# Decoder trunk on eight cores: six of eight column blocks of the gate maps as seven half products in place of eight

**Trace summary.** How to read it: one execution, slowest core, us unless ns; L and a number is a source line. 1 busy time by engine, 2 the same in 40 slices (tenths; PEclk the granted TensorE clock), 3 DMA queues, 4 the chain that set the end, 5 groups by cost and what they waited for, 6 DMA issues and landing times.

```text
span 935.8 us, 16674 instructions; the slowest of 8 cores (934.7 to 935.8 us)
## 1 busy us (share of the span) xinstructions
PE 898.7 (96%) x5162; PEld 480.8 (51%) x5162; DVE 645.7 (69%) x901; ACT 430.2 (46%) x779; POOL 77.3 (8%) x115
## 2 busy tenths in 40 slices
PE   2899999999999999999999999999999999999996
PEld 1457868476877544444444444444444444444443
DVE  4797145588688646564557869695959796888857
ACT  4686257645577522222223362525343484434253
POOL 2121020100200111101000000000000000000000
PEclk9999999999999999999999999999999999999999
DMA  8984322220604598899849577575756666595914
GB/s 239 324 249 68 46 49 44 49 38 2 68 17 64 80 180 177 174 156 158 236 134 277 95 113 158 91 158 91 156 92 140 109 121 127 102 227 87 238 47 158
DMA packets 47941, 120.20 MB, mean 128 GB/s; under 512 B 22896, under 2 KB 22896, under 8 KB 41712
## 3 DMA queue, kind: packets, MB, share of 16 engines
q0 software_dynamic: 19328, 69.83, 45.0%
q1 hardware_dynamic: 28528, 49.29, 16.8%
HBM read 151.20 MB, written 16.78 MB: 179 GB/s over the span
## 4 chain that ended last, share of the span: by engine, by line
PE 89%; ACT 3%; issue 3%; DVE 2%; DMA 2%; DVEq 0%; SPq 0%; ACTq 0%; POOLq 0%
PE psf L533 23%; PE psf L788 20%; PE psf L841 18%; PE psf L577 8%; PE psf L581 6%; PE psf L588 3%; PE psf L798 3%; PE psf L611 1%; PE psf L659 1%; DMA arena<-w_in 1%; DMA arena<-xh 1%; PE psf L725 1%; ACT arena L912 1%; PE psf L653 1%; PE psf L673 1%
## 5 line engine op out<-in xcount | busy, mean ns | idle before, releaser
L533 PE MATMUL psf<-arena 128*128 128x512 bf16 x1024 | 221.7, 379 | 0.0
L788 PE MATMUL psf<-arena 128*128 128x512 bf16 x896 | 194.8, 379 | 0.7 <-ACT psf L1029 0.7
L841 PE MATMUL psf<-arena 128*128 128x512 bf16 x784 | 170.4, 379 | 0.0
L533 PEld LDWEIGHTS psf<-arena 128*128 128x128 bf16 x1024 | 100.0, 98 | 119.9
L788 PEld LDWEIGHTS psf<-arena 128*128 128x128 bf16 x896 | 87.5, 98 | 106.8 <-issue 1.6
L1304 DVE SCALAR_TENSOR_TENSOR arena<-psf,arena 128x512 f32<-128x512 f32 x184 | 128.5, 746 | 9.7 <-PE psf L798 5.8
L841 PEld LDWEIGHTS psf<-arena 128*128 128x128 bf16 x784 | 76.7, 98 | 92.5
L577 PE MATMUL psf<-arena 128*128 128x512 bf16 (+1 forms) x480 | 113.8, 378 | 4.3 <-DMA arena<-w_in 3.7
L1029 ACT ACTIVATE psf<-psf 128x512 f32<-128x512 f32 x60 | 33.3, 592 | 138.2 <-PE psf L788 93.8
L1270 DVE TENSOR_TENSOR arena<-psf,arena 128x512 f32<-128x512 f32 x64 | 44.0, 691 | 73.1 <-PE psf L533 73.1
L1018 ACT ACTIVATE arena<-psf 128x512 f32<-128x512 f32 x64 | 38.1, 597 | 118.4 <-PE psf L533 118.4
(11 more groups left out here) (109 smaller groups left out, 916.4 us busy)
## 6 DMA issues: line engine op xcount, KB each, us to landing
arena<-xh SPq DMA_DIRECT2D x48, 512.0 KB, 10.3
arena<-w_m POOLq DMA_DIRECT2D x24, 1024.0 KB, 10.3
arena<-w1t POOLq DMA_DIRECT2D x8, 2048.0 KB, 18.6
arena<-w_in POOLq DMA_DIRECT2D x20, 512.0 KB, 10.1
arena<-w_m POOLq DMA_DIRECT2D x16, 512.0 KB, 12.6
w1t<-arena SPq DMA_DIRECT2D x8, 1024.0 KB, 6.6
y<-arena SPq DMA_DIRECT2D x15, 512.0 KB, 3.3
arena<-w_m POOLq DMA_DIRECT2D x16, 256.0 KB, 15.0
```

Source lines behind the costliest of these rows:

```text
L533: inst = pe.matmul(o, lhsT=l, rhs=r, start=i == 0, stop=i == len(pairs) - 1)
L788: inst = pe.matmul(o, lhsT=w1_part(wp, kc, 2 * g + x), rhs=MP[ps][mp][:, kc, :], start=opens and kc == 0, stop=kc == 3, skip_group_check=True)
L841: inst = pe.matmul(o, lhsT=HP[hp][:, f, q * 128:(q + 1) * 128], rhs=WP[wp][:, f, :], start=opens and f == 0, stop=f == 3, skip_group_check ...
```

**Starting point.**

- time, median of 3 runs: 937.63 us (937.13 to 937.76)
- the profiled execution: its time, its span: 937.42 us, 935.8 us
- TensorE busy: 898.7 us, 96% of the span
- VectorE, ScalarE busy: 645.7 us, 430.2 us
- chain that ended last: PE 89%, ACT 3%, issue 3%, DVE 2%, DMA 2%
- gates' stage in the trace, first gate matmul to last merge: 309.6 us to 483.7 us
- granted TensorE clock of the cores: 0.997 to 0.999

**Task.**

```
 u = _rmsnorm(h, norm_mix_g[l])                       # (16384, 1024)
 z = u @ w_in[l]
 q, k, v, pz, ga, gp = split(z)                        # ga, gp: 1024 columns each
 a = _attention_branch(q, k, v)                        # (16384, 256)
 p = _pool_branch(pz, w_pool_grp[l], pool_scale[l])    # (16384, 768)
 merged = sigmoid(ga) * (a @ w_att_out[l]) + sigmoid(gp) * (p @ w_pool_out[l])
 h = h + merged @ w_out[l]
 m = _rmsnorm(h, norm_mlp_g[l])
 h = h + square(relu(m @ w_mlp_in[l])) @ w_mlp_out[l]  # 4096 hidden columns
 return _rmsnorm(h, norm_final_g)
```

**Modification.** For column blocks 2 to 7 the two gate maps are taken in six steps n, each of two column blocks by two token blocks of 512, with both gates side by side (x = 0, 1). Each step makes seven products of four matmuls for each gate (p1, x, v, p2, u, y, w), with two puts back into PSUM (one by ScalarE, one by VectorE), and the `at` and `po` groups ("11", "22", "21", "12") between them. VectorE makes the sums of u (`u_sum`, 8 operations of 128x2048 bf16) and of the gates' weights (`gate_sums`, 24 operations of 128x512 bf16). The MLP's weight sums are cut into 16 pieces of 128x512 in place of 8 of 128x1024, in four buffers, and stand at other places. The loads of `w_out`, of the rows of x and of the gains move to other places of the queues, some because their memory holds sums until then.

```diff
-NPREP = 8
-PREP_AT = (7, 8, 12, 13, 17, 18, 22, 23)
+NPREP = 16
+def gate_banks(n):
+    return {"a": ((0, 1), (2, 3))[n % 2], "e": ((2, 3), (0, 1))[n % 2], "d": (4, 5), "b": (6, 7)}
+GATE_PARTS = {"11": (0, 0), "12": (1, 0), "21": (0, 1), "22": (1, 1)}
+GATE_ORDER = (("p1", "M11", "W11", "a", True), ("x", "S3", "T3", "d", True), ("v", "S2", "T2", "b", False),
+              ("p2", "M12", "W21", "a", False), ("u", "S1", "T1", "b", False), "11", ("y", "M22", "T4", "d", False),
+              "22", ("w", "S4", "W22", "b", False), "21", "12")
+MAP_BANKS = {"11": "e", "22": "a", "21": "e", "12": "a"}
+GATE_STEPS = 6
+PREP_AT = {("it", 2): (0, 1), ("it", 3): (2, 3), ("it", 7): (4, 5), (1, "v"): (6, 7), (2, "v"): (8, 9), (2, "11"): (10,),
+           (3, "v"): (11,), (3, "11"): (12,), (3, "21"): (13,), (4, "v"): (14,), (4, "11"): (15,)}
+GSUM_AT = {("it", 2): ((1, 0), (1, 1)), ("it", 6): ((2, 0),), (1, "11"): ((2, 1),), (2, "12"): ((3, 0),), (3, "11"): ((3, 1),)}
+USUM_AT = {("it", 4): ((0, "S1"), (0, "S2")), ("it", 5): ((0, "S4"),), ("it", 6): ((0, "S3"),), (0, "v"): ((1, "S1"), (1, "S2")),
+           (0, "11"): ((1, "S4"),), (0, "21"): ((1, "S3"),)}
+PREP_BUF = (0, 1, 2, 3, 0, 1, 2, 3, 0, 1, 2, 0, 1, 2, 0, 1)
+def prep_use(n):
+    return PREP_BUF[:n + 1].count(PREP_BUF[n])
...
-for jp in range(4):
-    W_LAST["ga%d" % jp], W_LAST["gp%d" % jp] = ("ga", 2 * jp + 1, 3), ("gp", 2 * jp + 1, 3)
+W_LAST["ga0"], W_LAST["gp0"] = ("ga", 1, 3), ("gp", 1, 3)
+for jp in range(1, 4):
+    W_LAST["ga%d" % jp], W_LAST["gp%d" % jp] = ("gq", 2 * jp - 1, "w", 0), ("gq", 2 * jp - 1, "w", 1)
...
+    for n in range(GATE_STEPS):
+        bank = gate_banks(n)
+        for item in GATE_ORDER:
+            for x in range(2):
+                if isinstance(item, str):
+                    B.fill(("gm", n, item, x), bank[MAP_BANKS[item]][x], "dve")
+                    continue
+                name = item[0]
+                if name == "v":
+                    B.put(("gput_b", n, x), bank["b"][x])
+                B.fill(("gq", n, name, x), bank[item[3]][x], "dve" if name == "u" else "act", name not in ("p1", "v"))
+                if name == "v":
+                    B.put(("gput_d", n, x), bank["d"][x])
...
-            hbuf[s] = V(176 + 4 * s if s < 7 else 40 + 4 * (s - 7) if s < 9 else 72 + 4 * (s - 9), 4 * KB)
+            hbuf[s] = V(4 * (8 + s if s < 2 else 45 + s - 2 if s < 5 else 18 + s - 5 if s < 12 else 48 + s - 12 if s < 15 else 44), 4 * KB)
...
-        prep = [V(176 + 14 * i, 14 * KB, BF16, "p (s n) -> p s n", s=7) for i in range(2)]
+        prep = [V(o, 7 * KB, BF16, "p (s n) -> p s n", s=7) for o in (112, 119, 168, 160)]
         PREP = {"W11": 0, "W21": 1, "W22": 2, "W12": 3, "T3": 3, "T1": 4, "T2": 5, "T4": 6}
+        GS = [V(80 + 2 * i, 2 * KB) for i in range(8)]
+        G_SLOT = {"11": 0, "21": 2, "12": 4, "22": 6}
+        def quarters(m, t0, sums):
+            out = {"M%d%d" % (T + 1, k + 1): m[:, 4 * k:4 * k + 4, t0 + 512 * T:t0 + 512 * T + 512] for T in range(2) for k in range(2)}
+            out["S3"] = out["M21"]
+            out["S1"], out["S2"], out["S4"] = sums
+            return out
+        UP = [quarters(uT, 1024 * Tp, [V(180 + 12 * Tp + 4 * i, 4 * KB, BF16, "p (k t) -> p k t", k=4) for i in range(3)])
+              for Tp in range(2)]
+        WG = {}
+        for jp in range(1, 4):
+            for x, gate in enumerate(("ga", "gp")):
+                w = w_at["%s%d" % (gate, jp)]
+                homes = ((178, 179, 204), (205, 206, 142)) if jp == 2 else ((140, 141, 54), (55, 176, 177))
+                parts = {"W%d%d" % (k + 1, n + 1): w[:, 4 * k:4 * k + 4, 128 * n:128 * n + 128] for k in range(2) for n in range(2)}
+                parts["T3"] = parts["W12"]
+                for o, name in zip(homes[x], ("T1", "T2", "T4")):
+                    parts[name] = V(o, KB, BF16, "p (k n) -> p k n", k=4)
+                WG[jp, x] = parts
...
-            for j in range(8):
+            for j in range(2):
                 jp = j // 2
                 cs = slice((j % 2) * 128, (j % 2 + 1) * 128)
                 es_ = slice(j * 128, (j + 1) * 128)
@@ -753,10 +813,41 @@
                     dense(pe, ("po", j, T), [(Wc[:, m, es_], pooled[:, m, ts]) for m in range(6)])
+            for n in range(GATE_STEPS):
+                jp, Tp = 1 + n // 2, n % 2
+                for item in GATE_ORDER:
+                    if isinstance(item, str):
+                        c, t = GATE_PARTS[item]
+                        j, T = 2 * jp + c, 2 * Tp + t
+                        es_, ts = slice(j * 128, (j + 1) * 128), slice(T * 512, (T + 1) * 512)
+                        dense(pe, ("gm", n, item, 0), [(wat[:, kc, es_], aT[:, kc, ts]) for kc in range(2)])
+                        dense(pe, ("gm", n, item, 1), [(Wc[:, m, es_], pooled[:, m, ts]) for m in range(6)])
+                        continue
+                    name, mp, wp, _, opens = item
+                    if name == "p1" and Tp == 0:
+                        loaded(pe, "ga%d" % jp)
+                        loaded(pe, "gp%d" % jp)
+                    if name == "x":
+                        if jp == 1:
+                            pe.wait_ge(usum_done, 4 * (Tp + 1))
+                        if Tp == 0:
+                            pe.wait_ge(gsum_done, 8 * jp)
+                    for x in range(2):
+                        key = ("gq", n, name, x)
+                        if name == "p2":
+                            emptied(pe, [("gput_b", n, x)])
+                        if name == "u":
+                            emptied(pe, [("gput_d", n, x)])
+                        o = claim(pe, key)[:, 0:512]
+                        for kc in range(4):
+                            inst = pe.matmul(o, lhsT=WG[jp, x][wp][:, kc, :], rhs=UP[Tp][mp][:, kc, :],
+                                             start=opens and kc == 0, stop=kc == 3, skip_group_check=True)
+                        inst.then_inc(ps_full[at[key][0]], 1)
             pe.wait_ge(wo_in, 16)
             for s in range(16):
-                if s % 4 == 0:
-                    pe.wait_ge(merged_done, 4 * 7 + s // 4 + 1)
+                if s % 8 == 0:
+                    pe.wait_ge(merged_done, 28 + s // 2)
...
-            for it in range(32):
+            for it in range(8):
                 j, T = divmod(it, 4)
                 if it >= 2:
                     j2, T2 = divmod(it - 2, 4)
@@ -1016,6 +1107,34 @@
                 for i, what in enumerate(("ga", "gp")):
                     key = (what, j, T)
                     act.activation(out=sg[it % 2][i], in_=w512(full(act, key)), func=AF.Sigmoid).then_inc(ps_done[at[key][0]], 1)
+            def gate_buffer_left(n, i):
+                act.wait_ge(merged_done, 8 + 4 * (n - 1) + i if n else 8)
+            def sigmoids(n, name, part):
+                for x in range(2):
+                    key = ("gq", n, name, x)
+                    act.activation(out=GS[G_SLOT[part] + x], in_=w512(full(act, key)), func=AF.Sigmoid).then_inc(ps_done[at[key][0]], 1)
+            for n in range(GATE_STEPS):
+                for x in range(2):
+                    key = ("gput_b", n, x)
+                    full(act, ("gq", n, "p1", x))
+                    ps = claim(act, key)
+                    act.activation(out=ps[:, 0:512], in_=w512(psf[at["gq", n, "p1", x][0]]), func=AF.Copy).then_inc(ps_done[at[key][0]], 1)
+                gate_buffer_left(n, 2)
+                for x in range(2):
+                    key = ("gq", n, "x", x)
+                    act.activation(out=GS[6 + x], in_=w512(full(act, key)), func=AF.Copy).then_inc(ps_done[at[key][0]], 1)
+                sigmoids(n, "p2", "11")
+                for x in range(2):
+                    emptied(act, [("gq", n, "u", x)])
+                    act.activation(out=GS[6 + x], in_=GS[6 + x], func=AF.Sigmoid).then_inc(sig22_done, 1)
+                gate_buffer_left(n, 3)
+                sigmoids(n, "y", "21")
+                gate_buffer_left(n, 4)
+                sigmoids(n, "w", "12")
...
+            def u_sum(Tp, name):
+                n = 4 * Tp + ("S1", "S2", "S4", "S3").index(name)
+                out, in0, in1, op = {"S1": ("S1", "M21", "M22", ALU.add), "S2": ("S2", "S1", "M11", ALU.subtract),
+                                     "S4": ("S4", "M12", "S2", ALU.subtract), "S3": ("S3", "M11", "M21", ALU.subtract)}[name]
+                if name in ("S2", "S4"):
+                    dve.wait_ge(usum_done, n)
+                dve.tensor_tensor(out=UP[Tp][out], in0=UP[Tp][in0], in1=UP[Tp][in1], op=op).then_inc(usum_done, 1)
+            def gate_sums(jp, x):
+                n = 8 * (jp - 1) + 4 * x
+                W11, W12, W21, W22, T1, T2, T4 = (WG[jp, x][name] for name in ("W11", "W12", "W21", "W22", "T1", "T2", "T4"))
+                loaded(dve, "%s%d" % (("ga", "gp")[x], jp))
+                dve.tensor_tensor(out=T1, in0=W12, in1=W11, op=ALU.subtract).then_inc(gsum_done, 1)
```

(148 more changed lines are left out.)

**Estimate beforehand.** The prediction took TensorE to bound the kernel where the change acts. Its sum was 937.6 - 10.4 + 0.5 + 3.7 + 0.8 = 932.2 us, with 928.3 to 937.0 us in 8 of 10 cases.

**Outcome.** The kernel now needs 2.3% more time.

| | before | after |
|---|---|---|
| time, median | 937.69 us | 960.75 us |
| ratio, 95% interval | | 1.0231 (1.0211 to 1.0252) |
| spans of the 8 cores, profiled execution | 934.7 to 935.8 us | 938.0 to 959.3 us |
| TensorE busy | 898.7 us | 898.6 us |
| chain that ended last, share of DMA | 2% | 10% |

The kernel became 2.3% slower.

A forecast was written before the change was run, and what follows sets the result against it.

The forecast's parts named there:

- The saving of 10.4 us: Gates' six steps: 48 fewer gate matmuls of 0.216 us each, all on TensorE's path, take 10.4 us off.
- Hardly any wait within the steps (0.5 us): Inside the gates' six steps: VectorE, ScalarE and the puts keep up with TensorE's 19.0 us per step; 0.5 us allowed.
- 3.7 us behind the third iteration: VectorE's 16 sums there, some 6 us, delay the fourth iteration's pool copies, so TensorE's gate matmuls lose 3.7 us.
- 0.8 us for w_out: Load of w_out, issued near 457 us, lands at about 475 us as TensorE needs it; 0.8 us allowed, least certain.
- way to the other side: w_out shares queues with three x blocks, lands 6 us late; each step waits about 1 us for a put; 943 us.

**Why the prediction was wrong.**

It forecast 932.2 us, faster with 0.83; the kernel took 960.75 us, outside the range of 928.3 to 937.0 us. The differences below start from 959.93 us, its median without one execution of 1119.33 us. The main cause is that two weight loads of the MLP, 3 MB together, were moved into the midst of a chain of transposing DMAs: put back ahead of it, they give back 18.7 of the 22.3 us by which the kernel is slower than the one before.

- **The saving of 10.4 us: right.** 48 matmuls of 0.216 us were taken off TensorE. With the two weight loads put back, VectorE's sums spread over the stage and w_out in time, four cores had spans of 925.7 to 927.4 us, on average 8.9 us below the same cores of the kernel before. The work is really gone, and nearly all of it reaches the end.
- **Hardly any wait within the steps (0.5 us): right.** TensorE had no idle time before any of the half products of 340 to 460 us on the slowest core.
- **3.7 us behind the third iteration: the wait right, its price too low.** The wait was 3.2 to 3.7 us on all cores, as VectorE's 16 sums, some 6 us, pushed the pool copies from 331.2 to 338.0 us. But on seven of eight cores the granted clock then fell below 1.00 on average for the next stretch (0.85 to 0.96 in 340:360 us), part of it spent at the lower of its two levels, 1.2 GHz. The slowest core got 78 matmuls into 20 us in which it made 94 in the kernel before. With both weight loads early, spreading the sums gave 6.6 us back, not 3.7. The Trainium skill says in "TensorE: Matmul & The Clock Gate", section "HAM oscillation — how this bites in real kernels", that waits between bursts of matmuls bring the slow clock back. The traces agree on seven cores: from 320 to 360 us the clock was 1.00 in the kernel before and is so again once the wait is gone. On the eighth core it stayed at 1.00 in spite of a wait of 3.7 us, so the fall doesn't follow each time.
- **0.8 us for w_out: too low.** TensorE waited 0.9 to 3.5 us for it. On the slowest core it was issued at 461.3 us, not 457 us, and took 20.3 us, not 18.5 us. With both weight loads early and the sums spread, the slowest core was the one that waited for it longest, 4.1 us and a clock of 0.97 and 0.95 behind it, and the kernel stood 7.4 us above the 927.2 us of the saving alone (934.6 us).
- **The step that failed: the sum ended with w_out, and counted the stage behind it, the output map, as unchanged.** The change moves two more loads there, and the prediction gave them no term. Nor were they in its way to the other side, which was w_out 6 us late and a wait of about 1 us in each step. These are the main cause of the result. The 1 MB of the first MLP weights is asked for behind the third normalised block, and the 2 MB of their sums behind the eighth, while another queue makes a transposing DMA of each block. With both put back ahead of the transposes the kernel took 941.25 us, 18.7 us less; with only the first put back, 951.52 us. The kernel before with nothing but these two moved took 962.69 us, 25 us more.

How 3 MB of loads cost 19 us goes in three links. A transpose that lands 3.1 to 3.9 us after its issue ahead of such a load took 5.4 to 30.3 us beside it. VectorE has three buffers for the blocks and stops when the transpose three back is late. It waited 25.5 us for transposes on the slowest core and never in the kernel before, so TensorE's banks for the output map stay full: 6.4 us of wait on the slowest core, and 3.4 us more at the start of the MLP. And ScalarE, which squares each block in order, reaches its first copy of the MLP late, which is 3.8 to 8.0 us of TensorE on every core, behind which the clock fell to 0.74 to 0.84 in 540:560 us on six cores. The stall of 20 us strikes only some cores, and others each time, but the time is that of the slowest of eight.

The sum with the measured prices: 937.6 - 10.4 + 7.4 (w_out and its clock) + 6.6 (VectorE's sums in the gates' stage) + 10.3 (load of the weight sums) + 8.4 (load of the first weights, w1a) = 959.9 us. It closes because each price is a difference of two runs and the 7.4 us is the remainder, not a measurement by itself. Nor do the two loads simply add: in the kernel before, w1a alone late cost 1 us.

The Trainium skill, "Advanced Engine Details and Errata", section "X-Bar Transpose (TRN2)", says that transposing DMAs are as fast as plain ones. No row here speaks against it: in the stall a transpose of 256 KB landed after 24.8 us, the plain load of 512 KB of x issued behind it after 28.6 us and the load of w1a itself after 29.0 us. Ahead of the stall a transpose took 3.2 us and such a load of x 3.9 us. So it isn't transposing that is slow beside the load; all that is under way becomes slow together.

**What to carry to other kernels.**

When a change moves loads, go through every transfer that is under way where each one lands, not only through the engine that needs its data: small DMAs that sit in a chain with few buffers, as the transposes do here, pay for a large load beside them. Read how long a DMA took from its landing, or from who waited for it: the row of the queue showed 1.22 us for a transpose that took 24.8 us. Issue large loads ahead of such a chain; far behind it wasn't tried here. On several cores, look at the spread of the spans first, since a stall that strikes two cores in eight is paid by all. And a wait of a few us of a busy TensorE can cost more than its length, if the granted clock falls behind it: here 6.6 us for 3.2 to 3.8 us.

**What the runs showed of the hardware.**

While the third and fourth transposes were under way, the DMA engines were not idle: they were busy and moved little. These are stretches of 10 us of core 3 of the kernel after, with the stall, and of core 7, without; the last two columns are the mean share of time that the DMA engines were busy, and GB/s.

```profile
500.00:510.00 10.00, 10.00 (x48) 4.53 (x47) 3.63 (x5) 2.30 (x4) 0.00 (x0) 1.00 1.26 74
510.00:520.00 10.00, 8.35 (x39) 3.61 (x37) 0.00 (x0) 0.00 (x0) 0.00 (x0) 1.00 1.05 35
```

```profile
500.00:510.00 10.00, 10.00 (x48) 4.54 (x47) 5.84 (x8) 3.37 (x6) 0.00 (x0) 1.00 1.16 213
510.00:520.00 10.00, 10.00 (x48) 4.56 (x47) 6.80 (x9) 3.54 (x7) 0.75 (x1) 1.00 1.09 300
```

On core 3 the load of w1a itself took 29.0 us to land, on core 0, without the stall, 10.2 us. Both queues were slow together, with a DMA share above 1.0 and 35 to 74 GB/s, where a like share (1.09 to 1.16) moved 213 to 300 GB/s on core 7. What the engines did in that time, and why the stall comes on some cores only, no run here shows.
